# First loads in halves and value products of 512 columns in a hybrid attention layer

## What was changed

The first x tile and the first two weight slots come in halves, and their splits and products follow by halves. The products of the first two key slots alternate tile by tile. The scale by key is taken on VectorE from the broadcast row scales (times the identity, summed along the row) and no longer from sums that TensorE makes with keys on the partitions. A value slot holds 256 rows of the weights by 512 columns; four slots make the values of four key tiles, and the four slots are loaded and split again for the other four key tiles. The value slots stand earlier in the order.

```diff
     k_blocks("d", 0, 2)
+    v_pass("d", 0)
     one("Q", "d", 0)
-    s.append(("V", "d", 0, 0))
-    s.append(("V", "d", 0, 1))
     one("Q", "d", 1)
+    v_pass("d", 1)
     k_blocks("d", 2, 3)
     one("Q", "d", 2)
     k_blocks("d", 3, 4)
     one("Q", "d", 3)
-    v_halves("d", 1)
     k_blocks("s", 0, 2)
-    v_halves("s", 0)
+    v_pass("s", 0)
     one("Q", "s", 0)
+    one("Q", "s", 1)
+    v_pass("s", 1)
     k_blocks("s", 2, 3)
-    one("Q", "s", 1)
+    one("Q", "s", 2)
     k_blocks("s", 3, 4)
-    one("Q", "s", 2)
     one("Q", "s", 3)
-    v_halves("s", 1)
...
-            parts = 4 if kind in "KV" and n else 1
+            parts = {"K": 4, "V": 2}.get(kind, 1) if n > 1 else 1
             for part in range(parts):
                 done = list(late)
                 late.clear()
                 steps.append(("mm", n, part))
                 steps.extend([("ev", g) for g in done])
                 if fill:
                     steps.extend(fill.pop(0))
                 if part == 0:
                     steps.extend(los)
-                if n == 0:
-                    late.extend([group_of[n, 0], group_of[n, 1]])
+                if n == 1:
+                    late.extend(range(4))
...
         project_to(2)
         steps.append(("scales",))
-        project_to(at["V", "d"][0] + 1)
+        project_to(at["V", "d"][0] + 1, [[("row_sums",)]])
+        project_to(at["V", "d"][3] + 1)
         steps.append(("bias",))
-        project_to(at["K", "d"][2])
-        project_to(at["K", "s"][0], [[]] + diff_pair(0))
+        project_to(at["V", "d"][4])
+        project_to(at["K", "s"][0], diff_pair(0))
         project_to(at["Q", "s"][0], diff_pair(1))
-        project_to(at["K", "s"][2])
+        project_to(at["V", "s"][4])
...
+                sp.dma_start(g_mix[:, :], t["norm_mix_g"]).then_inc(g_ld, 16)
+                early_load(0)
+                sp.dma_start(XT[:, 0, 512:S], t["xt"][0][:, 512:S]).then_inc(x0_ld, 16)
+                early_load(1)
+                for k in range(1, 4):
+                    x_load(k)
+                rest_load(0)
+                rest_load(1)
+                for k in range(4, KT):
+                    x_load(k)
...
             def _(act):
-                act.dma_start(g_mix[:, :], t["norm_mix_g"]).then_inc(g_ld, 16)
+                act.dma_start(XT[:, 0, 0:512], t["xt"][0][:, 0:512]).then_inc(x_ld[0], 16)
...
                 def scales():
-                    act.wait_ge(s_sum, 1)
-                    act.activation(rr[:, 0, :], bank(7, KT), ACT.Ln, bias=eps[:, 0:1], scale=1.0 / D).then_inc(s_rt, 1)
+                    for c in range(2):
+                        act.wait_ge(s_bc, c + 1)
+                        act.activation(RB[:, c * 512:(c + 1) * 512], bank(4 + c), ACT.Ln, bias=eps[:, 0:1],
+                                       scale=1.0 / D).then_inc(s_rt, 1)
                     act.wait_ge(s_rt, 2)
-                    act.activation(rr[:, 1, :], rr[:, 0, :], ACT.Exp, scale=-0.5).then_inc(s_rr, 1)
+                    act.activation(RB[:, :], RB[:, :], ACT.Exp, scale=-0.5).then_inc(s_rb, 1)
+                    act.wait_ge(s_rb, 1)
+                    act.activation(RBQ[:, :], RB[:, Q0:S], ACT.Copy).then_inc(s_rb, 1)
                     act.wait_ge(s_lam, 2)
                     act.activation(lam_e[:, :], lam_s[:, :], ACT.Exp).then_inc(s_lame, 1)
...
                 def scales():
+                    dve.wait_ge(s_rb, 1)
+                    dve.wait_ge(s_mem, 7)
+                    dve.tensor_tensor(DG, RB[:, :].rearrange("p (k c) -> p k c", k=KT),
+                                      ident[:, :].rearrange("p (a c) -> p a c", a=1).to_broadcast((P, KT, P)),
+                                      ALU.mult).then_inc(s_dg, 1)
+                    dve.wait_ge(s_dg, 1)
+                    dve.tensor_reduce(rr[:, 1, :], DG, AX.X, ALU.add).then_inc(s_rr, 1)
                     dve.wait_ge(c_ld, 2 * 16)
...
+                        for k in range(KT):
+                            first_keys(0, k)
+                            first_keys(1, k)
...
-                                    last = pe.matmul(PS[:, groups[g][4], x * 256:(x + 1) * 256],
-                                                     HT[:, j, 4 * kh + k, kt * P:(kt + 1) * P], w[:, i, k, :],
-                                                     start=kh == 0 and x == 0 and k == 0 and i == j,
-                                                     stop=kh == 1 and k == 3 and i == 1, skip_group_check=True)
+                                    last = pe.matmul(bank(groups[g][4]), HT[:, j, 2 * q + x, kt * P:(kt + 1) * P],
+                                                     w[:, i, x, :], start=q == 0 and x == 0 and i == j,
+                                                     stop=q == 3 and x == 1 and i == 1)
```

More of the change, by code:

```diff
@@ L65, in k_blocks, with v_pass @@
         s.extend([("K", fam, i) for i in range(a, b)])
-    def v_halves(fam, u):
-        s.extend([("V", fam, u, h) for h in range(2)])
+    def v_pass(fam, u):
+        s.extend([("V", fam, u, q) for q in range(4)])
     def one(*slot):
@@ L108 @@
 FIRST_HELD = SLOTS.index(("gate", 2 * KT - HELD))
-LAST_VALUE = SLOTS.index(("V", "s", 1, 1))
+LAST_WIDE = SLOTS.index(("K", "s", 3))
 RAW_A, RAW_B, PAIRS = 4, 12, 3
-SHARED = LAST_VALUE + 1
-WARM_UP = 15
+SHARED = LAST_WIDE + 1
+WARM_UP = 13
+EARLY = 4
 SPLIT = [n for n, s in enumerate(SLOTS) if s[0] in ("K", "V", "down")]
@@ L188, in build @@
         KB = [sbuf(two, f"K{i}", [P, 2, S], f32r) for i in range(4)]
-        VB = [sbuf(two, f"V{i}", [P, KT, 2 * P]) for i in range(2)]
+        VB = sbuf(two, "V", [P, KT, 4 * P])
         three = ExitStack()
@@ L198, in build @@
         AT = sbuf(three, "AT", [P, KT, Q])
+        DG = AT[:, :, 0:P]
         HS = sbuf(three, "HS", [P, KT, 2 * HALO])
@@ L213, in build @@
         XT = sbuf(two, "XT", [P, KT, S])
-        SQX = sbuf(two, "SQX", [P, 2, S])
+        SQX = sbuf(two, "SQX", [P, 3, S])
         acc = sbuf(two, "acc", [P, S])
@@ L248, in build @@
         x_ld = [sem(f"x_loaded{k}") for k in range(KT)]
+        x0_ld = sem("x_second_half_loaded")
+        e_ld = [sem(f"early_weights_loaded{i}") for i in range(2)]
+        e_hi, e_lo = sem("first_keys_weights_hi"), sem("first_keys_weights_lo")
         g_ld, c_ld, bt_ld = sem("g_mix_loaded"), sem("consts_loaded"), sem("bias_loaded")
@@ L308, in multiplied @@
             if kind == "V":
-                halves = [m for m in range(n + 1) if SLOTS[m][0] == "V" and SLOTS[m][3] == 0]
-                return (p_half, len(halves)) if i == 0 else (p_mm, group_of[n, 3] + 1)
+                begun = [m for m in range(n + 1) if SLOTS[m][0] == "V" and SLOTS[m][3] < 3]
+                return (p_half, len(begun)) if i < 3 else (p_mm, group_of[n, 3] + 1)
             if kind in ("Q", "gate"):
@@ L317, in multiplied, with split_done @@
             return {"out": o_mm, "a": f_a, "b": f_b, "down": f_dn}[kind], i + 1
+        def split_done(n):
+            return (e_lo, n + 3) if n < 2 else (w_lo, SPLIT.index(n) - 1)
         def raw_free(n):
-            return (w_lo, SPLIT.index(n) + 1) if n in SPLIT else multiplied(n)
+            return split_done(n) if n in SPLIT else multiplied(n)
         def wait_weights(pe, n):
             if n in SPLIT:
-                pe.wait_ge(w_lo, SPLIT.index(n) + 1)
+                pe.wait_ge(*split_done(n))
             else:
@@ L342, in build @@
                 turn += 2
-            elif s[0] == "V" and s[3] == 1:
+            elif s[0] == "V" and s[3] == 3:
                 for b in range(4):
-                    group_of[n, b] = group_of[n - 1, b] = len(groups)
-                    groups.append(("V", s[1], s[2], b, (turn + b) % 4))
+                    for q in range(4):
+                        group_of[n - q, b] = len(groups)
+                    groups.append(("V", s[1], s[2], b, (6, 7, 4, 5)[b] if s[1:3] == ("d", 0) else (turn + b) % 4))
             elif s[0] == "diff_out":
@@ L408, in project @@
                     steps.extend(los)
-                if n == 0:
-                    late.extend([group_of[n, 0], group_of[n, 1]])
+                if n == 1:
+                    late.extend(range(4))
                 elif kind == "K" and part % 2:
                     late.append(group_of[n, part // 2])
-                elif kind == "V" and SLOTS[n][3] == 1:
-                    late.append(group_of[n, part])
+                elif kind == "V" and SLOTS[n][3] == 3:
+                    late.extend([group_of[n, 2 * part], group_of[n, 2 * part + 1]])
                 elif kind in ("Q", "gate"):
@@ L421, in diff_pair @@
             i = 3 * u
-            return [[("score", i, 0)], [], [("turn", i)], [("score", i + 1, 0), ("score", i + 1, 1)], [], [],
-                    [("turn", i + 1)], [("av", i + 1)], [("score", i + 2, 0), ("score", i + 2, 1)], [], [],
-                    [("turn", i + 2)], [("av", i + 2)] + ([("zero_q",)] if u else []), [], [], []]
```

(187 more changed lines are left out.)

17 lines of the change are left out of this document (5 added, 12 removed).

## The computation

```python
h = rms_norm(x, norm_mix_g)
# one projection: diff q, k, v (512 columns each), sb q, k, v (512 each), two gates (1024 each)
proj = h @ w_in
y_diff = differential_attention(dq, dk, dv, rel_bias, lam, subln_g, lambda_init)   # 4 heads, 2 softmax maps each
y_sb = stick_breaking_attention(sq, sk, sv)                                        # 8 heads, prefix products over keys
x = x + (gate_diff * (y_diff @ w_branch_diff) + gate_sb * (y_sb @ w_branch_sb)) @ w_out
h = rms_norm(x, norm_ffn_g)
x = x + (gelu(causal_depthwise_conv(h @ w_up_a)) * (h @ w_up_b)) @ w_ffn_down
return rms_norm(x, norm_final_g)
```

## Baseline

| | |
|---|---|
| time before, median of 3 runs | 458.18 us (457.78 to 458.39) |
| profiled execution | 458.1 us |
| its span, slowest core | 456.4 us |
| TensorE busy | 441.9 us (97%) |
| VectorE busy | 232.4 us (51%) |
| ScalarE busy | 182.8 us (40%) |
| moved by DMA | 71.34 MB, 156 GB/s over the span |

### One profiled run, no edit

How to read it: one execution, slowest core, us unless ns; L and a number is a source line. 1 busy time by engine, 2 the same in 40 slices (tenths; PEclk the granted TensorE clock), 3 DMA queues, 4 the chain that set the end, 5 groups by cost and what they waited for, 6 DMA issues and landing times.

```text
span 456.4 us, 8002 instructions; the slowest of 8 cores (452.7 to 456.4 us)
## 1 busy us (share of the span) xinstructions
PE 441.9 (97%) x3170; PEld 409.5 (90%) x3170; DVE 232.4 (51%) x553; ACT 182.8 (40%) x375; POOL 12.5 (3%) x26
## 2 busy tenths in 40 slices
PE   5999999989999999999999999999999999999993
PEld 5779997879977899988999999999999999999992
DVE  1975412667114551257764766743317565555554
ACT  3945231413222332346453553513246434434444
POOL 1041000000000010000000000000000000000001
PEclk9799999999999999999999999999999999999999
DMA  7972102303201100201320099987999899999401
GB/s 212 322 252 72 69 9 85 93 0 139 93 0 47 46 2 1 92 18 76 95 93 0 1 297 314 338 298 229 240 330 325 282 306 319 317 321 314 156 1 46
DMA packets 21044, 71.34 MB, mean 156 GB/s; under 512 B 2376, under 2 KB 3820, under 8 KB 21008
## 3 DMA queue, kind: packets, MB, share of 16 engines
q1 hardware_dynamic: 20864, 70.84, 47.8%
q10 hardware_dynamic: 144, 0.00, 0.0%
HBM read 70.31 MB, written 0.52 MB: 155 GB/s over the span
## 4 chain that ended last, share of the span: by engine, by line
PE 93%; DVE 3%; DMA 2%; ACT 1%; issue 1%; SPq 0%; ACTq 0%; DVEq 0%
PE PS L1233 20%; PE PS L1217 12%; PE PS L1258 9%; PE PS L1437 9%; PE PS L1450 9%; PE PS L1471 7%; PE PS L1184 5%; PE PS L1416 3%; PE PS L1386 3%; PE PS L1301 3%; PE PS L1374 3%; DMA RA<-in_weights 2%; PE PS L1357 2%; PE PS L1332 2%; PE PS L1401 2%; PE PS L1248 2%
## 5 line engine op out<-in xcount | busy, mean ns | idle before, releaser
L1233 PE MATMUL PS<-WA,HT 128*128 128x256 f32 x768 | 96.9, 286 | 0.0
L1233 PEld LDWEIGHTS PS<-WA,HT 128*128 128x128 f32 x768 | 93.7, 192 | 1.2 <-issue 0.7
L1217 PE MATMUL PS<-HT,WA 128*128 128x512 f32 x288 | 69.5, 394 | 0.0
L1217 PEld LDWEIGHTS PS<-HT,WA 128*128 128x128 f32 x288 | 53.1, 188 | 11.5 <-issue 0.7
L810 DVE TENSOR_TENSOR WA<-RA,WA 128x1024 fp32r<-128x1024 f32 x22 | 26.8, 1219 | 28.8 <-ACT WA L612 28.6
L1471 PE MATMUL PS<-WA,GH 128*128 128x512 f32 x132 | 35.6, 407 | 0.0
L1437 PEld LDWEIGHTS PS<-H,RBW 128*128 128x128 f32 x256 | 31.0, 190 | 1.3
L1437 PE MATMUL PS<-H,RBW 128*128 128x130 f32 x256 | 31.2, 274 | 0.0
L1450 PE MATMUL PS<-H,RBW 128*128 128x128 f32 x256 | 31.2, 275 | 0.0
L1258 PE MATMUL PS<-HQ,RA 128*128 128x130 f32 x256 | 30.9, 275 | 0.0
L1258 PEld LDWEIGHTS PS<-HQ,RA 128*128 128x128 f32 x256 | 30.3, 190 | 0.5
(11 more groups left out here) (156 smaller groups left out, 651.0 us busy)
## 6 DMA issues: line engine op xcount, KB each, us to landing
RBW<-in_weights SPq DMA_DIRECT2D x72, 512.0 KB, 6.4
RA<-in_weights SPq DMA_DIRECT2D x50, 512.0 KB, 5.6
XT<-in_xt SPq DMA_DIRECT2D x8, 512.0 KB, 11.4
XO<-in_xt SPq DMA_DIRECT2D x1, 520.0 KB, 17.6
BT<-in_rel_win SPq DMA_DIRECT2D x1, 512.0 KB
GF<-in_norm_final_g SPq DMA_DIRECT2D x1, 512.0 KB, 9.1
out_y<-ZR SPq DMA_DIRECT2D x2, 256.0 KB, 2.2
packed<-in_packed SPq DMA_DIRECT2D x1, 190.0 KB, 15.2
```

The costliest lines, as they stand in the source:

```text
L1217: last = pe.matmul(bank(groups[g][4]), w[:, i, k, :], HT[:, j, k, c * 512:(c + 1) * 512], start=k == 0 and i == j, stop=k == KT - 1 and i ...
L1233: last = pe.matmul(PS[:, groups[g][4], x * 256:(x + 1) * 256], HT[:, j, 4 * kh + k, kt * P:(kt + 1) * P], w[:, i, k, :], start=kh == 0 and ...
```

## Timing with the edit

About level: a run takes 0.28% less time than it did.

The changed kernel takes 457.57 us (median of 20 runs) beside 458.55 us for the kernel before on the same chip: a ratio of 0.9972 (95% interval 0.9962 to 0.9983), or 1.3 us less by the ratio. Runs in which the cores of one die ran at a lower clock are left out of the ratio.

The account below looks back on a forecast made before the run. TensorE, busy for 97% of the span, was taken to bound the kernel: 458.2 - 5.7 (earlier start and sums) - 4.2 (value products) + 7.5 (waits) = 455.8 us, range 451 to 460.

Parts of the forecast that it names:

- TensorE bounds the kernel, and waits count in full: Whole kernel: TensorE is busy for 97% of the span, so each row lost or gained and any wait counts.
- The start and the sums without those by key: 5.7 us earlier: To the row sums: first products near 8 us, not 12.36, and per-key sums of 1.84 us leave TensorE; 5.7 us earlier.
- Value products of 512 columns save 4.2 us: Value products: 768 of 256 columns take 96.9 us; as 384 of 512 columns they cost 92.7 us, 4.2 us saved.
- A wait of 6.5 us before the third value slot: VectorE makes key scales and evicts four key groups before that split: done after about 20 us, TensorE there after 13.5.
- No price for the clock: The sum added 7.5 us for waits; a drop of TensorE's clock stood only in the strongest way to slower.
- the way to a slower kernel: The wait also drops TensorE's clock and softmax chains wait twice more, for about 460 us; chance of slower 0.24.
- One more microsecond at the last score of the first pair: At the last score of the first pair, fewer products stand beside it: 1 us more of wait.
- Twice the splits of value weights go into slack: Value weights are loaded and split twice, eight more slots, mostly in the slack of the other engines.

## Review

### Why the prediction was right in direction and too large in size

The main cause of the measured outcome is that nearly all that the change earns is given back at one place: TensorE waits 6.1 us for the split of the third value slot, and its clock is low behind it, which costs 2.2 us more. With that one split put ahead of the key scales and nothing else changed, TensorE took 29.18 us from the row sums to the first score, 7.7 us less than the 36.91 us of a run on the same chip that left the split in its place (36.77 us on the chip of the result). That kernel took 0.9844 of the time of the kernel before; the change as it stands took 0.9972, on the other chip.

- *TensorE bounds the kernel, and waits count in full.* Right. It is busy for 96% of the span, and the wait stands in the time.
- *The start and the sums without those by key: 5.7 us earlier.* The mechanism was right and the size too large: 4.6 us on the mean of eight cores (38.44 to 33.86 us). The forecast was worked out from the traced core of the kernel before, whose first product at 12.36 us was the latest of its eight; their mean was 10.66 us. After the change the mean is 7.29 us, but the slowest core starts at 9.54 us. On the slowest core of each, which sets the time, the gain is 4.1 us (40.35 to 36.30 us). With whole first loads put back the row sums ended about 2.2 us later, so the loads in halves did bring a good part of it.
- *Value products of 512 columns save 4.2 us.* Right, and a little low. The group's busy time fell by 3.4 us (96.9 to 93.5), but the slow products behind the wait are in it. Counted from each product's start to the next one's, idle time left out, on the mean of eight cores, the value products take 94.36 us before, 91.43 us after, and 89.26 us when the wait is filled with products whose results nobody reads: 5.1 us saved at the full clock, 2.2 us of it lost again. What the sum left out is that the key products, unchanged in number, took 1.4 us more (67.24 to 68.65 us; their busy time rose from 69.5 to 71.1 us). The last eight of their groups of twelve, between products of stick-breaking, take 2.92 to 2.96 us each where they took 2.72 to 2.96 us; the cause of that stays open.
- *A wait of 6.5 us before the third value slot.* Right: 6.1 us, on all cores. The working had two slips: 3 + 2 + 3 + 5.8 is 13.8 and not 13.5, and the evictions in the rows take 2.0 to 2.3 us and not 2.1 to 2.3. From the end of the first keys (34.58 us on the traced core) the split was done after 18.9 us, not 20, and TensorE there after 12.9 us, so both were about 1 us too long and the difference held. With the key scales moved behind the split it fell to 3.2 us, so the order of VectorE's work made it, as argued: key scales about half, four evictions the rest.
- *No price for the clock.* This step failed, and it is the largest error of the sum: a wait was charged with its own length and with nothing for the products behind it, and these cost 2.2 us. The slower clock was named only as part of the way to a slower kernel. With 24 products whose results nobody reads put in the wait the clock stayed at 1.00 and the stretch took 2.2 us less, though the wait was no shorter. The Trainium skill says in "TensorE: Matmul & The Clock Gate", section "HAM oscillation — how this bites in real kernels", that a long enough gap in TensorE's work brings the slow clock back, so that what follows starts cold; by that rule the 48 products behind the wait take longer. The trace agrees: 12.65 us behind the idle wait on the traced core (13.4 us on the mean of eight), 11.18 us behind the filled one.
- *One more microsecond at the last score of the first pair.* A wait of 1.1 us did appear behind that score, before the values of the pair's last head, but the kernel before had one of 1.4 us ahead of another head's values, which is gone. The difference is -0.3 us and not +1.
- *Twice the splits of value weights go into slack.* Right outside that one place: with the split moved ahead, sixteen value slots were split and no later wait for a split was longer than 0.8 us.

With the measured sizes the sum is -4.6 - 5.1 + 1.4 + 6.1 + 2.2 - 0.3 = -0.3 us; the last product came 0.9 us earlier on the mean of the cores. Of the 0.6 us between them about 0.4 us are small waits in stick-breaking (0.5 to 1.1 us on four cores) that the kernel before had and the changed one has not; the rest was not assigned. The time of the slowest core fell by 1.3 us. That the forecast was no further off is in part luck: the clock (2.2 us), the key products (1.4) and the start (1.1) came out worse than forecast, the wait at the last score (1.3), the value products (0.9) and the wait itself (0.4) better.

### What to carry to other kernels

When an order of work is changed, follow each engine's own order from the new event (here the row sums) to the next thing that the bounding engine waits for, and add up what stands ahead of it: a split of 1.2 us was late only because it stood behind 11 us of other steps of VectorE (3.2 us of them idle, for ScalarE's part of the evictions), while VectorE had been idle for 5.2 us just before; with it moved ahead no later wait for a split was longer than 0.8 us. Charge a wait of several microseconds on TensorE with the slow products behind it as well (here 2.2 us for a wait of 6.1 us), and take a start that depends on the first loads from all cores, not from the traced one.

### What the runs showed of the hardware that was not expected

A filled wait is cheaper than an idle one: 24 products whose results nobody reads took 2.2 us off the stretch, with the granted clock at 1.00 against 0.70 and 0.91.

The price of a wait differs from core to core. With the key scales put behind the split, TensorE waits 3.25 to 3.29 us on every core of one execution; on two cores the granted clock stays at 1.00 and the 48 products behind the wait take 11.2 us, on the other six it falls (means of 0.64 to 0.87 from 47 to 54 us) and they take 12.53 to 13.72 us. Behind the wait of 6.1 us they take 12.65 us or more on every core.

Chips differ by more than the change: from the end of stick-breaking to the last product the mean core takes 138.97 us on the first chip, with the clock at 1.00, and 153.7 to 154.6 us on the second, where it was 0.86 to 0.87 in the windows of one core, with the same instructions in that stretch. Ratios within a chip, and stretches with the same clock, are what can be compared.
